# A decoder layer's first loads: rows and half of wx through SyncE's queue, with new engine orders

**Profiler page.** One profiled execution on the slowest core, in us unless ns is written; L12 is line 12 of the kernel. 1 busy time (PEld: TensorE's weight loads), 2 busy tenths in 40 slices (PEclk: granted clock), 3 DMA queues, 4 the chain that ended last, 5 costly groups with the idle time before them and its releaser, 6 DMA issues.

```text
span 423.6 us, 6920 instructions; the slowest of 8 cores (419.0 to 423.6 us)
## 1 busy us (share of the span) xinstructions
PE 402.2 (95%) x2674; PEld 354.2 (84%) x2674; DVE 311.7 (74%) x598; ACT 262.0 (62%) x451; POOL 21.2 (5%) x45
## 2 busy tenths in 40 slices
PE   8787999999999999998999999999999999999990
PEld 3666776777996886776999999999999999999990
DVE  2825968999999978789998777777777766555314
ACT  2537869999857789999777444544544545444301
POOL 0300100150000001000000000000000000000001
PEclk9999999999999999999999999999999999999997
DMA  7996599340003423229883665555455456552002
GB/s 173 320 278 184 190 278 343 134 140 0 2 1 86 119 95 117 69 91 272 268 233 123 201 198 196 165 188 186 173 191 193 160 160 226 180 183 96 2 0 101
DMA packets 20448, 66.85 MB, mean 158 GB/s; under 512 B 2668, under 2 KB 2828, under 8 KB 20416
## 3 DMA queue, kind: packets, MB, share of 16 engines
q1 hardware_dynamic: 15840, 53.52, 40.3%
q0 software_dynamic: 3280, 10.75, 7.9%
q10 hardware_dynamic: 1296, 2.15, 1.8%
HBM read 65.19 MB, written 1.34 MB: 157 GB/s over the span
## 4 chain that ended last, share of the span: by engine, by line
PE 65%; ACT 13%; DMA 11%; DVE 8%; issue 1%; DVEq 0%; ACTq 0%; POOL 0%; SPq 0%
PE bank L608 19%; PE bank L609 19%; PE bank L610 19%; DMA row<-in_x_tok 4%; PE bank L685 4%; PE bank L646 3%; DMA raw_b<-in_xh 2%; DMA xrow<-in_x_tok 2%; DMA raw_a<-in_wx 2%; ACT s_p L1070 2%; ACT s_p L1077 1%; DVE x_lo L1327 1%; DVE qq L1430 1%; ACT xrow L956 1%; ACT qq L1042 1%
## 5 line engine op out<-in xcount | busy, mean ns | idle before, releaser
L979 ACT ACTIVATE w_hi<-w_raw 128x1024 fp32r<-128x1024 f32 (+1 forms) x76 | 78.8, 1036 | 86.5 <-PE bank L610 86.5
L1320 DVE TENSOR_TENSOR w_lo<-w_raw,w_hi 128x1024 fp32r<-128x1024 f32 (+1 forms) x76 | 90.5, 1191 | 14.8 <-ACT w_hi L979 14.8
L608 PE MATMUL bank<-u_hi,w_hi 128*128 128x260 f32 x352 | 99.7, 283 | 0.4 <-DVE u_lo L1809 0.3
L609 PE MATMUL bank<-u_lo,w_hi 128*128 128x260 f32 x352 | 99.4, 282 | 0.0
L610 PE MATMUL bank<-u_hi,w_lo 128*128 128x260 f32 x352 | 99.3, 282 | 0.0
L608 PEld LDWEIGHTS bank<-u_hi,w_hi 128*128 128x128 f32 x352 | 66.2, 188 | 0.9 <-DVE u_lo L1809 0.8
L608 PE MATMUL bank<-x_hi,wx_hi 128*128 128x512 f32 (+2 forms) x160 | 60.3, 377 | 6.5 <-DVE x_lo L1327 4.9
L610 PEld LDWEIGHTS bank<-u_hi,w_lo 128*128 128x128 f32 x352 | 66.3, 188 | 0.0
L609 PEld LDWEIGHTS bank<-u_lo,w_hi 128*128 128x128 f32 x352 | 66.1, 188 | 0.0
L609 PE MATMUL bank<-x_lo,wx_hi 128*128 128x512 f32 (+2 forms) x160 | 55.8, 349 | 0.0
L610 PE MATMUL bank<-x_hi,wx_lo 128*128 128x512 f32 (+2 forms) x160 | 55.6, 348 | 0.0
(11 more groups left out here) (223 smaller groups left out, 666.7 us busy)
## 6 DMA issues: line engine op xcount, KB each, us to landing
w_raw<-in_units SPq DMA_DIRECT2D x70, 512.0 KB, 4.5
w_raw<-in_units SPq DMA_DIRECT2D x16, 448.0 KB, 4.0
xrow<-in_x_tok POOLq DMA_DIRECT2D x12, 512.0 KB, 6.2
xo<-in_xl SPq DMA_DIRECT2D x4, 516.0 KB, 17.4
raw_b<-in_xh SPq DMA_DIRECT2D x8, 256.0 KB, 10.5
raw_a<-in_wx ACTq DMA_DIRECT2D x8, 256.0 KB, 12.0
row<-in_x_tok POOLq DMA_DIRECT2D x4, 512.0 KB, 18.7
raw_a<-in_xh SPq DMA_DIRECT2D x4, 512.0 KB, 13.9
```

The lines of the kernel that those rows point to most:

```text
L608: MM(out, wh, xh, start=first, stop=False)
L609: MM(out, wh, xl, start=False, stop=False)
L979: A(dst[:, 0:m], raw(n)[:, 0:m], ACT.Copy).then_inc(whi_ready, 1)
L1320: TT(dst[:, 0:m], raw(n)[:, 0:m], hi[:, 0:m], ALU.subtract).then_inc(w_ready, 1)
```

**Old kernel.**

- median of 3 runs: 426.58 us (425.64 to 475.55)
- the profiled execution's own time: 425.74 us
- its span, slowest core / all cores: 423.6 / 419.0 to 423.6 us
- busy share of the span: PE 95%, DVE 74%, ACT 62%
- PE busy, 0 to 40 us, by tens: 8.68, 7.83, 9.86, 6.78 us
- vec landed (VectorE's first read of it): 7.34 us
- PE busy, 50 to 90 us, by tens: 10.00 each
- first wx copy / first wx difference: 10.82 / 11.54 us
- moved by DMA, 10 to 20 / 20 to 30 us: 326 / 273 GB/s

**Computes.**

```python
u = rmsnorm(x, g_mix)
q, k, v, xb, yb = split(u @ w_in + b_in)       # w_in: 1024 x 1792
attn = sliding_window_attention(q, k, v)       # window 128, sinks, ALiBi
xc = causal_conv(xb, conv_w) + conv_b          # width 4
r, i = sigmoid(blockdiag(xc, w_a)), sigmoid(blockdiag(xc, w_i))
a = exp(-8 * r * softplus(-lam))
h[t] = a[t] * h[t-1] + sqrt(1 - a[t]**2) * i[t] * xc[t]
h2 = x + concat(attn, h * gelu(yb)) @ w_out + b_out
gate, up = split(rmsnorm(h2, g_ffn) @ w_ffn_in)       # hidden 2816
y = rmsnorm(h2 + (silu(gate) * up) @ w_ffn_out, g_final)
```

**Patch.** SyncE issues `vec`, four of the eight wx tiles and the first six row loads, in between the x tiles. ScalarE issues four wx tiles and GpSimd no row before the seventh. The nine constants go behind the residual in GpSimd's queue, and the first softmax waits for them. Nine dummy products become six. The lists of TensorE, ScalarE and VectorE are in another order, up to the attention's end; among them `along(0)` stands ahead of the last step of its block.

```diff
-WARM = 9
+WARM = 6
-HEAD_BUSY = 1
+WX_ACT = 4
+ROWS_SP = 6
@@ sync
+            sp.dma_start(vec[:, :], vecs).then_inc(vec_in, 16)
+            def load_wx(j):
+                lo, hi = HEAD_PARTS[j]
+                sp.dma_start(raw_a[:, lo * BLK:hi * BLK], wx[:, lo * BLK:hi * BLK]).then_inc(wx_in[j], 16)
...
             load_x(0, 2)
+            load_wx(4)
             load_x(0, 3)
             load_x(0, 4)
+            load_rows(0)
             load_x(0, 5)
+            load_rows(1)
+            load_wx(5)
+            load_rows(2)
+            load_wx(6)
             load_x(0, 6)
+            load_wx(7)
+            load_rows(3)
             load_x(0, 7)
             load_x(1, 0)
+            load_rows(4)
+            load_rows(5)
             load_x(1, 1)
...
@@ gpsimd
-                if k == 0:
-                    pool.wait_ge(wx_in[HEAD_BUSY], 16)
...
             load_rows(16)
+            load_residual()
             load_consts(0, 9)
-            load_residual()
@@ tensor
             x_step(0, 6)
+            along(0)
             x_step(0, 7)
-            along(0)
...
@@ scalar
-            act.dma_start(vec[:, :], vecs).then_inc(vec_in, 16)
-            for j, (lo, hi) in enumerate(HEAD_PARTS):
+            for j, (lo, hi) in enumerate(HEAD_PARTS[:WX_ACT]):
...
+            split_wx(0)
             x_tile(0)
-            x_tile(1)
-            split_wx(0)
-            x_tile(2)
             split_wx(1)
             split_wx(2)
+            x_tile(1)
+            x_tile(2)
+            x_tile(3)
             split_wx(3)
-            x_tile(3)
-            lam_exp()
+            rows(0)
             split_wx(4)
...
@@ vector, softmax_1
+                if s == 0:
+                    dve.wait_ge(const_in, 16 * len(CONSTS))
```

More of the change, by code:

```diff
@@ L289, in build @@
         x_in = [[sem(f"x_in{b}_{i}") for i in range(len(parts))] for b, parts in enumerate(X_PARTS)]
-        row0_in = [sem(f"row0_in{i}") for i in range(BLK // P)]
+        row0_in = [sem(f"row0_in{i}") for i in range(ROWS_SP)]
         xo_in = [sem(f"xo_in{i}") for i in range(len(PAIRS))]
@@ L434, in _, with load_rows @@
         def _(sp):
+            sp.dma_start(vec[:, :], vecs).then_inc(vec_in, 16)
+            def load_wx(j):
+                lo, hi = HEAD_PARTS[j]
+                sp.dma_start(raw_a[:, lo * BLK:hi * BLK], wx[:, lo * BLK:hi * BLK]).then_inc(wx_in[j], 16)
+            def load_rows(k):
+                m = ROWS[k]
+                if k < BLK // P:
+                    sp.dma_start(row0[:, k, :], x_tok[m * P:m * P + P, :]).then_inc(row0_in[k], 16)
+                else:
+                    sp.dma_start(xrow[:, k % 2, :], x_tok[m * P:m * P + P, :]).then_inc(row0_in[k], 16)
             def load_unit(n):
@@ L477, in _ @@
             load_x(2, 2)
+            load_last(1)
+            load_last(2)
             load_unit(0)
-            load_last(1)
             load_unit(1)
-            load_last(2)
-            load_last(3)
             load_x(2, 3)
             load_unit(2)
+            load_last(3)
             load_unit(3)
@@ L544, in load_rows @@
                 n = P if m < SEQ // P else DT
-                if k == 0:
-                    pool.wait_ge(wx_in[HEAD_BUSY], 16)
[L547 to L551, removed]
+                pool.wait_ge(sq_done, k - 1)
                 pool.dma_start(xrow[0:n, k % 2, :], x_tok[m * P:m * P + n, :]).then_inc(xrow_in[k % 2], 16)
@@ L566, in load_residual @@
                 pool.dma_start(hT[:, :, :], xl[:, :, REST:LASTW]).then_inc(res_in, 16)
[L568 to L571, removed]
             load_ident()
-            load_rows(4)
-            load_rows(5)
             load_rows(6)
+            load_rows(7)
             load_gates()
-            load_rows(7)
             load_rows(8)
@@ L807, in _ @@
             x_step(1, 3)
-            gates(0)
             x_step(1, 4)
             along(1)
-            gates(1)
+            gates(0)
             x_step(1, 5)
             x_step(1, 6)
+            gates(1)
+            x_step(1, 7)
             gates(2)
-            x_step(1, 7)
             gates(3)
             x_step(2, 0)
+            gates(4)
             x_step(2, 1)
-            gates(4)
             x_step(2, 2)
@@ L822, in _ @@
             gates(5)
+            along(3)
             x_step(2, 4)
-            along(3)
             gates(6)
@@ L837, in _ @@
             x_step(3, 6)
+            gates(8)
             x_step(3, 7)
-            gates(8)
             x_step(4, 0)
@@ L842, in _ @@
             x_step(4, 2)
+            x_step(4, 3)
             gates(9)
-            x_step(4, 3)
             x_step(4, 4)
             x_step(4, 5)
+            gates(10)
             x_step(4, 6)
-            gates(10)
             x_step(4, 7)
@@ L858, in _ @@
             in_unit(3)
-            gates(15)
             scores(1)
             in_unit(4)
+            probs_T(0, 0)
+            gates(15)
+            smp_scores()
             in_unit(5)
-            probs_T(0, 0)
-            smp_scores()
             gates(16)
+            in_unit(6)
             probs_T(0, 1)
-            in_unit(6)
+            scores(2)
             gates(17)
             probs_T(1, 0)
-            scores(2)
+            in_unit(7)
             values_T()
+            gates(18)
             probs_T(1, 1)
-            gates(18)
-            in_unit(7)
+            attend(0)
             gates(19)
@@ L877, in _ @@
             scores(3)
-            attend(0)
             smp_attend()
@@ L881, in _ @@
             probs_T(2, 0)
+            attend(1)
+            probs_T(2, 1)
             in_unit(9)
-            probs_T(2, 1)
-            attend(1)
+            attend(2)
             probs_T(3, 0)
-            attend(2)
+            out_unit(0, 0, 2)
             probs_T(3, 1)
-            out_unit(0, 0, 2)
+            attend(3)
             out_unit(1, 0, 2)
-            attend(3)
             out_unit(2, 0, 2)
+            out_unit(0, 2, 4)
+            out_unit(1, 2, 4)
+            out_unit(2, 2, 4)
             out_unit(3, 0, 2)
-            out_unit(0, 2, 4)
-            out_unit(2, 2, 4)
-            out_unit(1, 2, 4)
+            out_unit(3, 2, 4)
             out_unit(0, 4, 8)
@@ L898, in _ @@
             out_unit(2, 4, 8)
-            out_unit(3, 2, 4)
             out_unit(3, 4, 8)
@@ L949, in rows @@
                 n = P if m < SEQ // P else DT
-                if k < BLK // P:
+                t = row0[:, k, :] if k < BLK // P else xrow[0:n, k % 2, :]
+                if k < ROWS_SP:
                     act.wait_ge(row0_in[k], 16)
-                    t = row0[:, k, :]
                 else:
-                    act.wait_ge(xrow_in[k % 2], 16 * ((k - BLK // P) // 2 + 1))
-                    t = xrow[0:n, k % 2, :]
+                    act.wait_ge(xrow_in[k % 2], 16 * ((k - ROWS_SP) // 2 + 1))
                 A(t, t, ACT.Square, accum_out=sum_x[0:n, m:m + 1]).then_inc(sq_done, 1)
@@ L1135, in _ @@
             split_wx(5)
+            rows(1)
+            rows(2)
+            split_wx(6)
             x_tile(5)
-            rows(0)
             x_tile(6)
[L1139 to L1142, removed]
             split_wx(7)
@@ L1145, in _ @@
             stds(0)
+            x_tile(7)
             x_tile(8)
+            rows(4)
             keep_along(0)
-            rows(4)
             x_tile(9)
+            rows(5)
             x_tile(10)
             x_tile(11)
-            rows(5)
             x_tile(12)
+            rows(6)
             x_tile(13)
             x_tile(14)
+            rows(7)
             x_tile(15)
+            stds(1)
+            lam_exp()
+            keep_along(1)
             x_tile(16)
             x_tile(17)
-            rows(6)
-            rows(7)
-            stds(1)
+            rows(8)
             decay(0)
+            rows(9)
             x_tile(18)
-            rows(8)
+            x_tile(19)
             decay(1)
-            x_tile(19)
-            rows(9)
             x_tile(20)
-            x_tile(21)
-            keep_along(1)
+            rows(10)
             decay(2)
-            rows(10)
+            rows(11)
             decay(3)
-            rows(11)
+            rows(12)
             root(0)
-            rows(12)
             stds(2)
@@ L1179, in _ @@
             rows(13)
+            x_tile(21)
             rows(14)
             x_tile(22)
+            keep_along(3)
             decay(5)
-            keep_along(3)
             x_tile(23)
+            x_tile(24)
+            x_tile(25)
             rows(15)
-            x_tile(24)
             rows(16)
             stds(3)
-            x_tile(25)
             x_tile(26)
-            x_tile(27)
             keep_along(2)
             decay(6)
+            x_tile(27)
             x_tile(28)
+            decay(7)
             x_tile(29)
-            decay(7)
             x_tile(30)
@@ L1212, in _ @@
             decay(14)
+            exps(0)
+            norms(0)
             in_read_unit(3)
```

(190 more changed lines are left out.)

**Outcome.** Run time went up by 0.88%.

The kernel after took 430.61 us (median of 4 runs, 429.3 to 431.51). Its ratio to the kernel before is 1.0088, with a 95% interval of 1.0059 to 1.0117: 0.9% slower, where 420.0 had been forecast.

A forecast was written before the change was run, and what follows sets the result against it. TensorE was taken to set the pace in the first 45 us whenever fed; wins of 3.0, 2.5 and 1.5 us sum to 7.0, less 0.5 for VectorE, giving 420.0 us, range 416.0 to 425.0.

The forecast's parts named there:

- what is won ahead of the stretch from 45 us on moves all of it: From 45 us to the input projection's end TensorE is busy without a gap, so time won earlier shifts that whole stretch.
- took off 0.5 us: Deduction from the summed 7.0 us, because VectorE, about 99% busy in such a stretch, can't follow everywhere.
- The first product, 3.0 us won: Kernel start: with four wx loads on ScalarE instead of eight, TensorE's first product comes near 10 instead of 12.95 us.
- the 6 MB of the first eight steps: Eight x and wx tiles and four rows need about 20 us at some 300 GB/s, in time for 2.8 us a step.
- The second gap, 2.5 us: TensorE's 2.73 us wait for an x tile behind ScalarE's row load: rows in reading order, wx tiles ahead, win 2.5 us.
- the third, 1.5 us: TensorE's 1.56 us wait for the first z block: rstd products ahead of the last step win 1.5 us.
- the three gaps: Three times in the first 45 us when TensorE is unfed; closing them was to win 7.0 us in sum.
- Three dummy products fewer cost nothing: Kernel start: dropping three dummy products costs no time, as TensorE was idle after them.
- The feared way to slower: First softmax waits for constants behind the residual's 1 MB, x tiles starve behind rows: near 430; slower by over 2%, 0.04.

**Why the prediction was wrong.**

**The outcome and its main cause.** The kernel became 0.9% slower, 430.6 us, where 420.0 was forecast. What the head of the kernel won was given back in the third block of 512 columns, by the new order of two lists. TensorE's has two groups of `gates` products side by side, so that the second waits until `decay`, the ScalarE step that reads their two banks, has freed them; ScalarE's puts the square of a row ahead of that `decay`. On the slowest core this row's load, issued at 58.4 us while the prefetch of x tiles and weights kept the DMA engines full, could be read only at 69.2. TensorE stood 3.05 us, where it stood 1.45 on a core that had its row in time, and then lost another 1.7, by estimate, to the lower clock. With two `decay` steps put back ahead of the two rows, and nothing else changed, the kernel took 427.8 us and its ratio to the kernel before went from 1.0088 to 1.0005: the order of rows and `decay` is what made it slower. How much of the 0.9% is the wait and how much the clock behind it was not separated.

**The step that failed: what is won ahead of the stretch from 45 us on moves all of it.** It was argued from a TensorE without a gap in the profile before. But a full TensorE says that the others had just kept up, not that they could keep up sooner and in another order, and of ScalarE's list the forecast weighed only the first block. At the median of the eight cores the first block began to be emptied 2.0 us sooner (35.3 against 37.3 us), and the third 0.2 us later (97.6 against 97.4). The forecast took off 0.5 us for this and named VectorE, from one window of 10 us in which it was full; over 45 to 95 us VectorE had been busy for 44.2 and ScalarE for 42.8 of 50 us. Measured between the emptying of the second and of the third block, the stretch grew by 6.5 us on the slowest core, of which some 1.9 are work that had only moved there from the block before. The head's win did not show in the time even with the `decay` steps put back. When on top of that the `gates` products were moved apart to remove the last wait of 1.45 us, waits of 1.17 and 0.41 us stood at later ones and the kernel took 429.0 us. TensorE is held by what the other engines do in this stretch; whether by ScalarE or VectorE was not separated.

**The first product, 3.0 us won.** ScalarE was free earlier, as forecast, its table in at 3.9 us instead of 9.5. The first product came 3.6 us earlier at the median core (9.1 against 12.7), but only 1.3 on the slowest, which waited 4.94 us for its first x tile. It was not kept, either: on six cores the second step then waited 1.5 to 2.9 us for a wx tile, and on a seventh a later step 3.0 us for an x tile. With the second step's tiles moved forward in the lists its wait vanished, and waits for x tiles of 1.9 to 4.7 us a core stood in its place, at 430.0 us. And with nine dummy products in place of six, on the kernel with the `decay` steps put back, the first product came 2.9 us later at the median core and the time was no longer (426.6 against 427.8). As far as these runs show, the first block goes at the rate at which its tiles land, and not from its first product. The mis-sized term was the 6 MB of the first eight steps, put at about 20 us: on the slowest core the last of the four rows could be read only at 32.1 us, and on the others it was read between 25.2 and 29.6. That core's transfers went at 111 GB/s in the first 8 us and at 271 from 8 to 20, where some 300 were taken.

**The second gap, 2.5 us, and the third, 1.5 us.** Both of the old waits went on the slowest core, the one of 2.73 us for an x tile behind a row and the one of 1.56 us for the first z block. But on that core the products that spread rstd, now ahead of the block's last step, waited 2.45 us for the fourth row, and on two others the wait for the z block was still 1.2 us. Of the 7.0 us that the three gaps were to give, the slowest core had 1.6 when its first block was emptied. The gaps were also read on core 0, the slowest of before, as if every core had them: on the other seven no wait for an x tile was longer than 1.8 us.

**Three dummy products fewer cost nothing.** This was wrong for the clock. With six, TensorE began its first step earlier and then waited for tiles; on three of eight cores the granted clock fell to 1.2 GHz before 20 us behind such a wait, of 2.1 to 2.9 us, and on two more once before 50 us, one of them behind the wait for the fourth row. With nine, on the kernel with the `decay` steps put back, it fell on none before 50 us, against four with six, and the time was 426.6 against 427.8 us, which the intervals don't tell apart. The Trainium skill, "TensorE: Matmul & The Clock Gate", section "HAM oscillation — how this bites in real kernels", describes waits for loads between bursts of products that put the array back to half rate. The trace agrees on the slowest core, with a mean clock of 0.83 from 30 to 40 us, where it waited 2.45 us, and again from 70 to 80, behind the wait of 3.05; but on another core a wait of 2.8 us for the gate banks left the clock at 1.00.

**The feared way to slower.** The constants behind the residual, together with x tiles starved behind rows, were to end near 430. The time came out there by luck, and not in this way: on none of the eight cores does a wait of VectorE for the constants show, from the third block's emptying to the end the slowest core took 324.5 us against 324.0, and with the new loads alone on the old lists the ratio was 0.9972 (0.9939 to 1.0005), no harm.

**What to carry to other kernels.**

An engine that works through a fixed list turns one late load into a stall of everybody whom the entries behind it serve; when loads or orders move, look at each entry that waits for a transfer and at who needs the next one, in every stage and not only where the change aims. Before counting a gap as won, ask whether the next tile will have landed and whether the neighbour engine has time to follow, and read the gap on all cores: the time is the slowest core's, and that can be another one afterwards. A wait of TensorE costs more than its length when the clock falls behind it: some 1.7 us on top of 3.05 here.

**What was not expected of the hardware.**

The same wait is priced unequally on cores that run the same program. In the kernel after a `gates` product waited on all eight, but the clock fell behind it on two alone, after waits of 3.05 us (to a mean of 0.83 from 70 to 80 us, on the slowest core) and of 2.5, while one of 2.8 us left it at 1.00. In the kernel with the second step's tiles moved forward it fell on four. And a row load of 512 KB, which lands 4.4 us after its issue at the median, was there for ScalarE only 10.9 us after it (58.36 to 69.24) while the DMA engines were full at 327 GB/s.
